# Long cross layers: scores and value products as three rounded products instead of plain fp32

**Trace summary.** One profiled execution on the slowest core, in us unless ns is written; L12 is line 12 of the kernel. 1 busy time (PEld: TensorE's weight loads), 2 busy tenths in 40 slices (PEclk: granted clock), 3 DMA queues, 4 the chain that ended last, 5 costly groups with the idle time before them and its releaser, 6 DMA issues.

```text
span 2218.2 us, 38240 instructions
## 1 busy us (share of the span) xinstructions
PE 2194.0 (99%) x16015; PEld 2041.3 (92%) x16015; DVE 1434.2 (65%) x1682; ACT 1073.9 (48%) x1320; POOL 118.8 (5%) x206
## 2 busy tenths in 40 slices
PE   9999999999999999999999999999999999999998
PEld 8989899888989989998999989998998999988997
DVE  6885655577656555566876676556556776677555
ACT  4554444357454444443656454444443465455442
POOL 3300000020000000000011000000000012000000
PEclk9999999999999999999999999999999999999999
DMA  8756555674645665565554665565565554565553
GB/s 245 220 181 209 168 183 190 200 203 151 209 152 183 197 225 173 191 218 187 169 163 136 204 205 171 190 219 180 190 200 196 181 172 155 162 217 173 191 181 123
DMA packets 349595, 413.92 MB, mean 187 GB/s; under 512 B 12013, under 2 KB 281513, under 8 KB 349297
## 3 DMA queue, kind: packets, MB, share of 16 engines
q1 hardware_dynamic: 339232, 377.19, 52.7%
q0 software_dynamic: 10192, 34.29, 5.1%
HBM read 406.44 MB, written 5.00 MB: 185 GB/s over the span
## 4 chain that ended last, share of the span: by engine, by line
PE 94%; DVE 3%; ACT 1%; issue 1%; DMA 0%; POOL 0%; DVEq 0%; ACTq 0%
PE bank L361 94%; ACT wh L1306 1%; DVE qkT L2167 0%; DVE wl L1881 0%; DVE x L1997 0%; DVE z L1992 0%; DMA rx<-rs 0%; PE bank L1267 0%; DVE stat L1956 0%; DVE z L1954 0%; DVE en_l L1881 0%; ACT em_h L1306 0%; DVE qkT L2165 0%; DVE mm_ L2206 0%; DVE cm L2204 0%
## 5 line engine op out<-in xcount | busy, mean ns | idle before, releaser
L1881 DVE TENSOR_TENSOR wl<-raw,wh 128x2048 fp32r<-128x2048 f32 (+2 forms) x344 | 759.1, 2212 | 498.7 <-ACT wh L1306 419.5
L361 PE MATMUL bank<-xl,wh 128*128 128x256 f32 x3144 | 877.8, 279 | 5.4 <-issue 4.0
L361 PE MATMUL bank<-xh,wl 128*128 128x256 f32 x3144 | 871.6, 277 | 0.0
L361 PE MATMUL bank<-xh,wh 128*128 128x256 f32 x3144 | 871.5, 277 | 0.0
L1306 ACT ACTIVATE wh<-raw 128x2048 fp32r<-128x2048 f32 (+2 forms) x344 | 634.6, 1850 | 320.8 <-PE bank L361 297.9
L361 PEld LDWEIGHTS bank<-xl,wh 128*128 128x128 f32 x3144 | 590.5, 188 | 12.9 <-issue 10.7
L361 PEld LDWEIGHTS bank<-xh,wl 128*128 128x128 f32 x3144 | 590.4, 188 | 0.6
L361 PEld LDWEIGHTS bank<-xh,wh 128*128 128x128 f32 x3144 | 590.2, 188 | 0.2
L361 PE MATMUL bank<-wl,hh 128*128 128x512 f32 x528 | 206.2, 390 | 0.0
L361 PE MATMUL bank<-wh,hh 128*128 128x512 f32 x528 | 205.7, 390 | 0.0
L361 PE MATMUL bank<-wh,hl 128*128 128x512 f32 x528 | 205.7, 390 | 0.0
(11 more groups left out here) (396 smaller groups left out, 3147.9 us busy)
## 6 DMA issues: line engine op xcount, KB each, us to landing
raw<-in_ffn_w_in SPq DMA_DIRECT2D x80, 1024.0 KB, 5.2
raw<-in_w_mix_in SPq DMA_DIRECT2D x56, 1024.0 KB, 5.2
raw<-in_ffn_w_gu SPq DMA_DIRECT2D x40, 1024.0 KB, 5.2
raw<-in_ffn_w_out SPq DMA_DIRECT2D x40, 1024.0 KB, 5.1
raw<-in_ffn_w_down SPq DMA_DIRECT2D x20, 1024.0 KB, 5.1
raw<-in_mem_wkv SPq DMA_DIRECT2D x16, 1024.0 KB, 5.4
raw<-in_even_w_in SPq DMA_DIRECT2D x12, 1024.0 KB, 5.9
raw<-in_w_branch SPq DMA_DIRECT2D x24, 512.0 KB, 3.6
```

The source lines that it names most:

```text
L361: ins = pe.transpose(o, a, b) if transpose else pe.matmul(o, a, b, start=start, stop=stop)
L1881: dve.tensor_tensor(part_of(t, 1)[:, half:], raw_tile(t)[:, half:], part_of(t, 0)[:, half:].bitcast(F32), ALU.subtract).then_inc(sig("w_lo ...
```

**Starting point.**

| | us |
|---|---|
| median of 3 runs | 2221.16 (2218.44 to 2223.59) |
| the profiled execution's own time | 2219.97 |
| its span in the profile | 2218.2 |
| PE busy | 2194.0 (99%) |
| PE weight loads busy | 2041.3 (92%) |
| VectorE (DVE) busy | 1434.2 (65%) |
| ScalarE (ACT) busy | 1073.9 (48%) |
| chain that ended last | PE 94%, DVE 3%, ACT 1% |

**Task.**

```python
def memory_cross_attention(x, mem, wq, wkv, wo):
    B_, S, _ = x.shape
    M = mem.shape[1]                                   # 256
    q = (x @ wq).reshape(B_, S, X_HEADS, X_HEAD_DIM) * (X_HEAD_DIM ** -0.5)
    k, v = jnp.split(mem @ wkv, 2, axis=-1)
    k = k.reshape(B_, M, X_HEADS, X_HEAD_DIM)
    v = v.reshape(B_, M, X_HEADS, X_HEAD_DIM)
    p = jax.nn.softmax(jnp.einsum('bshd,bmhd->bhsm', q, k).astype(jnp.float32), axis=-1)
    o = jnp.einsum('bhsm,bmhd->bshd', p.astype(v.dtype), v)
    return o.reshape(B_, S, D_MODEL) @ wo
```

**Change tried.** In the two long cross layers the fp32 score and value matmuls become `three` rounded products each. Queries, keys, values and transposed probabilities are each written as a rounded high part by ScalarE and a remainder by VectorE; both read the same PSUM bank, which is free only after both (`frees=2`). The value copies move from VectorE to ScalarE. The new remainders lie in buffers idle at that time (`oh`, `ol`, the bytes of `z` and of `logit`). VectorE waits in `rounded` for ScalarE's copy before it subtracts.

```diff
 PE, cross:
-proj_T(("xq", j, n), [wq[:, n * S:n * S + S]], KC, xh, xl)
+proj_T(("xq", j, n), [wq[:, n * S:n * S + S]], KC, xh, xl, frees=2)
...
-mm(o[:, tb * S:tb * S + S], xq[:, c * t + i, tb * P:tb * P + P], xk[:, c * t + i, :],
-   i == 0, i == c - 1, ("S", unit[0] + t) if tb == 1 and i == c - 1 else None)
+k, tok = c * t + i, slice(tb * P, tb * P + P)
+three(o[:, tb * S:tb * S + S], xq_r[:, k, tok], oh[:, k, tok],
+      xk_r[:, k, :], ol[:, k, :], i == 0, i == c - 1,
+      ("S", unit[0] + t) if tb == 1 and i == c - 1 else None)
...
-mm(o[:, i * S:i * S + S], xv[:, kb, (c * u + i) * P:(c * u + i + 1) * P],
-   probT[:, u % 2, kb * S:kb * S + S], kb == 0, kb == 1,
-   ("O", unit[0] + u) if i == c - 1 and kb == 1 else None)
+f, q = slice((c * u + i) * P, (c * u + i + 1) * P), slice(kb * S, kb * S + S)
+three(o[:, i * S:i * S + S], xv_r[:, kb, f], z_r[:, kb, f],
+      probT_r[:, u % 2, q], logit_r[:, u % 2, q], kb == 0, kb == 1,
+      ("O", unit[0] + u) if i == c - 1 and kb == 1 else None)
 ACT:
+value_high(j + 1, 0)     # activation(xv_r <- bank, Copy), before the keys; half 1 after x_to_T
-act.activation(probT[:, g % 2, :], o[:, :], ACT.Copy)
+act.activation(dst[:, g % 2, :], o[:, :], ACT.Copy)     # dst = probT_r
 DVE, end of the layer before:
-free(name, dve.tensor_copy(xv[:, t, half * 512:half * 512 + 512], o[:, :]))
+value_low(j + 1, 0)
+for n in range(2 * c):
+    name = ("xk", j + 1, n)
+    k = slice(2 * n, 2 * n + 2)
+    free(name, dve.tensor_tensor(ol[:, k, :], two(rounded(name)[:, :]), xk_r[:, k, :], ALU.subtract))
+x_to_T(j + 1)
+value_low(j + 1, 1)
+def rounded(name):
+    o = get(name)
+    dve.wait_ge(bank_free[where[name][0]], where[name][3] - 1)
+    return o
+def value_low(j, half):
+    for t in range(TB):
+        name = ("xv", j, t, half)
+        f = slice(half * 512, half * 512 + 512)
+        free(name, dve.tensor_tensor(z_r[:, t, f], rounded(name)[:, :], xv_r[:, t, f], ALU.subtract))
 DVE, softmax, step t:
 normalise(unit[0] + t - 1, biased)
 ...
 neg_max(unit[0] + t, biased)
+if beside:
+    beside(t)
+if not biased and 2 <= t < n_units + 2:
+    g = unit[0] + t - 2
+    name = ("T", g)
+    free(name, dve.tensor_tensor(logit_r[:, g % 2, :], rounded(name)[:, :],
+                                 probT_r[:, g % 2, :], ALU.subtract))
 ...
 after(t - 4)
 DVE, cross:
+def query_low(n):
+    name = ("xq", j, n)
+    k = slice(2 * n, 2 * n + 2)
+    free(name, dve.scalar_tensor_tensor(oh[:, k, :], two(rounded(name)[:, :]), float((c * P) ** -0.5),
+                                        xq_r[:, k, :], ALU.mult, ALU.subtract))
+def beside(t):
+    if t < c:
+        query_low(t + c)
+for n in range(c):
+    query_low(n)
 split_to(ring_tile(where[("S", base)][2] + PARTS - 1))
-softmax(4, False, after)
+softmax(4, False, after, beside)
```

More of the change, by code:

```diff
@@ L92, in program @@
     x = sb("x", [P, TB, D])
+    st = ExitStack()
+    z_r = sb("z_r", [P, TB, D], F32R, st)
+    st.close()
     z = sb("z", [P, TB, D])
@@ L121, in program @@
     st.close()
+    st = ExitStack()
+    sb("gap_prob", [P, 1024], F32, st)
+    probT_r = sb("probT_r", [P, 2, 512], F32R, st)
+    logit_r = sb("logit_r", [P, 2, 512], F32R, st)
+    st.close()
     prob = sb("prob", [P, 2, 512])
@@ L148, in program @@
     xv = sb("xv", [P, TB, D], F32, st)
+    st.close()
+    st = ExitStack()
+    sb("gap_xq", [P, 32 + 2 * KC * S + TB * D], F32, st)
+    xq_r = sb("xq_r", [P, KC, S], F32R, st)
+    xk_r = sb("xk_r", [P, KC, S], F32R, st)
+    xv_r = sb("xv_r", [P, TB, D], F32R, st)
     st.close()
@@ L457, in proj_T, with proj_N @@
             owed[0] += 1
-        def proj_N(names, W, c0, width, k_total, sh, sl, steps=None, ring="work"):
+        def proj_N(names, W, c0, width, k_total, sh, sl, steps=None, ring="work", frees=1):
             per = min(TILE // width, k_total)
@@ L465, in proj_N @@
                     for name in names:
-                        take(name, ring)
+                        take(name, ring, frees)
                 o = [ps[where[name][0]] for name in names]
@@ L689, in values @@
                 proj_N([("xv", j, t, half) for t in range(TB)], wkv, 512 * c + half * 512, 512, KC, mh, ml, [k0],
-                       "acc" if half == c - 1 else "work")
+                       "acc" if half == c - 1 else "work", c)
             if c == 2:
@@ L695, in cross_kv @@
             for n in range(2 * c):
-                proj_T(("xk", j, n), [wkv[:, n * S:n * S + S]], KC, mh, ml)
+                proj_T(("xk", j, n), [wkv[:, n * S:n * S + S]], KC, mh, ml, frees=c)
             if c == 1:
@@ L736, in single_cross, with transposed_probs @@
             out_proj(j, wo, 4, oh, ol, need=lambda k: await_parts(base + k), ordered=opening)
-        def transposed_probs(u, src):
+        def transposed_probs(u, src, frees=1):
             pe.wait_ge(sig("prob_ready"), unit[0] + u + 1)
             name = ("T", unit[0] + u)
-            o = take(name)
+            o = take(name, frees=frees)
             for kb in range(TB):
@@ L763, in cross @@
                     u = t - 2
-                    transposed_probs(u, lambda tb, kb: prob[:, u % 2, tb * S + kb * P:tb * S + kb * P + P])
+                    transposed_probs(u, lambda tb, kb: prob[:, u % 2, tb * S + kb * P:tb * S + kb * P + P], 2)
                 if t < 4:
-                    await_read(("xq", j, t if c == 2 else t // 2))
+                    await_read(("xq", j, t))
                     o = take(("S", unit[0] + t))
@@ L769, in cross @@
                         for i in range(c):
-                            mm(o[:, tb * S:tb * S + S], xq[:, c * t + i, tb * P:tb * P + P], xk[:, c * t + i, :],
-                               i == 0, i == c - 1, ("S", unit[0] + t) if tb == 1 and i == c - 1 else None)
+                            k, tok = c * t + i, slice(tb * P, tb * P + P)
+                            three(o[:, tb * S:tb * S + S], xq_r[:, k, tok], oh[:, k, tok],
+                                  xk_r[:, k, :], ol[:, k, :], i == 0, i == c - 1,
+                                  ("S", unit[0] + t) if tb == 1 and i == c - 1 else None)
                 if t < c:
-                    proj_T(("xq", j, t + c), [wq[:, (t + c) * S:(t + c + 1) * S]], KC, xh, xl)
+                    proj_T(("xq", j, t + c), [wq[:, (t + c) * S:(t + c + 1) * S]], KC, xh, xl, frees=2)
                 if c == 2 and t == 5:
@@ L1376, in out_proj @@
                 c = cross_of(SUB[j + 1][1], 0)[4]
+                if c == 2:
+                    value_high(j + 1, 0)
                 for n in range(2 * c):
@@ L1379, in out_proj, with value_high @@
                     o = get(name)
-                    free(name, act.activation(xk[:, 2 * n:2 * n + 2, :], two(o[:, :]), ACT.Copy))
+                    free(name, act.activation((xk_r if c == 2 else xk)[:, 2 * n:2 * n + 2, :], two(o[:, :]), ACT.Copy))
                 x_to_T(j + 1)
+                if c == 2:
+                    value_high(j + 1, 1)
+        def value_high(j, half):
+            for t in range(TB):
+                name = ("xv", j, t, half)
+                o = get(name)
+                free(name, act.activation(xv_r[:, t, half * 512:half * 512 + 512], o[:, :], ACT.Copy))
         def exps(g, src, dst, k0=0):
@@ L1389, in exps, with probs_T @@
             return ins
-        def probs_T(g, look=PARTS - 1):
+        def probs_T(g, look=PARTS - 1, rounded=False):
             name = ("T", g)
             o = get(name, look)
-            free(name, act.activation(probT[:, g % 2, :], o[:, :], ACT.Copy))
+            dst = probT_r if rounded else probT
+            free(name, act.activation(dst[:, g % 2, :], o[:, :], ACT.Copy))
         def softmax(n_units, biased, after, beside=None):
@@ L1400, in softmax @@
                 if 2 <= t < n_units + 2:
-                    probs_T(unit[0] + t - 2)
+                    probs_T(unit[0] + t - 2, rounded=not biased)
                 if t < n_units:
@@ L1463, in query @@
                 o = get(name)
-                free(name, act.activation(xq[:, 2 * n:2 * n + 2, :], two(o[:, :]), ACT.Copy,
+                free(name, act.activation(xq_r[:, 2 * n:2 * n + 2, :], two(o[:, :]), ACT.Copy,
                                           scale=float((c * P) ** -0.5)))
@@ L2006, in out_proj, with softmax @@
                 c = cross_of(SUB[j + 1][1], 0)[4]
[L2007 to L2014, removed]
-                        free(name, dve.tensor_copy(xv[:, t, half * 512:half * 512 + 512], o[:, :]))
-        def softmax(n_units, biased, after):
+                if c == 2:
+                    value_low(j + 1, 0)
[4 more added lines that the diff above has]
+                x_to_T(j + 1)
+                if c == 2:
+                    value_low(j + 1, 1)
+        def rounded(name):
+            o = get(name)
+            dve.wait_ge(bank_free[where[name][0]], where[name][3] - 1)
+            return o
+        def value_low(j, half):
+            for t in range(TB):
+                name = ("xv", j, t, half)
```

(3 more changed lines are left out.)

**Forecast.** The prediction took TensorE to bound the kernel, 99% busy with 94% of the chain of waits. Saved products (-5.3 us) plus waits, 2 x (2.1 + 0.4 + 1.0), gave +1.7 us, so 2222.9 us, range 2216 to 2229.

**After the run.** The edit hardly moved the run time (+0.16%).

The changed kernel takes 2224.32 us (median of 20 runs) against 2219.88 us before (20 runs): a ratio of 1.0016, 95% interval 1.0009 to 1.0023, so 2 to 5 us slower. The forecast was 2222.9 us.

What follows compares the result with a forecast made beforehand.

Steps and rivals of the forecast that it cites:

- What was saved: Score and value blocks, both long cross layers: three rounded products per fp32 matmul save 0.33 us a block, 5.3 us on TensorE.
- The wait for head 1: After scores 2 in each layer: TensorE waits some 2.1 us because VectorE normalises head 1 behind the last query's remainder.
- The copy of that query: Before head 1's normalisation: the last query is copied only at 222.09 to 222.69, ahead of its remainder on VectorE.
- The wait of the second value product: At that product in each layer: TensorE waits about 0.4 us for its probabilities' remainder.
- The wait of the output projection: At its start in each layer: about 1.0 us, as head 2's remainder now comes before the output's remainder on VectorE.
- The sum: Over both long cross layers: -5.3 us of products plus 2 x (2.1 + 0.4 + 1.0) of waits gives +1.7 us.

**Why the prediction was right in direction and short in size.**

**The main cause.** The change makes the kernel slower because TensorE, which sets the time, gets new waits on VectorE that are longer than the work it saves, and because its clock falls behind one of them. In a long cross layer TensorE now waits 1.89 us for the normalised probabilities of head 1: VectorE takes the last query's remainder, and a weight remainder of 2.29 us, before it normalises them. With the remainders of the last two queries moved further back in VectorE's list and nothing else changed, the normalisation of head 1 comes ahead of that weight remainder too, and the kernel took 2216.99 us, against 2221.89 us for the changed kernel and 2219.85 us for the kernel before on the same chip.

**What was saved.** The prediction took 0.33 us for each of 16 blocks of scores or values, 5.3 us. The trace of the changed kernel at full clock has the value product of head 0 like this, 638.11 - 636.69 = 1.42 us, where four fp32 matmuls had taken 1.73 us:

```profile
636.69 0.28 PE L375 MATMUL bank<-logit_r,xv_r 128*128 128x256 f32 x1
...
638.11 0.60 PE L375 MATMUL bank<-ident,prob 128*128 128x128 f32 x4
```

So 0.31 us a block, 4.9 us in all: nearly right. The Trainium skill, page FP8 and Floating Point Precision, section TensorE Precision Notes, gives true fp32 four passes through the array; the trace agrees roughly, with 0.43 us for a fp32 matmul against 0.12 us for a rounded one, 3.7 to 1. Three products in place of one fp32 matmul thus saved less than a fifth of a block.

**The wait for head 1.** Forecast 2.1 us a layer, measured 1.89 us, and for the reason that was given: the weight remainder, then the query's remainder, then the normalisation. The copy of that query, which the forecast also put in this path, ended at 219.87 us, well before the weight remainder (221.53), and cost nothing.

**The wait of the second value product.** Forecast 0.4 us, for the remainder of its probabilities. In the changed kernel it isn't there: the value product of head 1 followed the transposition in front of it with no wait in the list. With the query remainders moved back, and so without the wait for head 1, it showed, with 0.31 us in each layer: the longer wait had covered it.

**The wait of the output projection.** Forecast 1.0 us a layer, measured 0.86 us where the clock held. With the output's remainder also taken ahead of the transposed probabilities' the kernel went from 2216.99 to 2214.81 us, and no wait was listed there any more.

**The step that failed.** The sum priced a wait at its own length, as if TensorE went on behind it at its old pace. In each of two traces of the changed kernel the clock fell to half behind one of the two waits for head 1: rounded products 0.21 us apart and not 0.12 us. From the layer's first score product to the second output product behind its last value product that layer took 34.42 us, and the other, with the same wait at full clock, 33.08 us: 1.34 us more, nearly as much as the forecast loss of 1.7 us for both layers. (The wait of the output projection behind it was 0.25 us shorter for it, 0.61 and not 0.86 us.) With the wait filled by 15 needless products the clock stayed at full speed in both layers (33.08 and 33.10 us), and the kernel took 2219.74 us. Against the kernel before the two stretches lose 0.95 us without the clock, less than forecast, and 2.27 us with one fall.

**What was luck.** The forecast priced the waits at 7.0 us for both layers, and at full clock they were 5.5 us; it put nothing down for the clock. The two errors work against each other. And it started from 2221.16 us, the median of the three runs it had, where 20 runs gave 2219.88: so 2222.9 us is only 1.4 us off the first measurement, though its change of 1.7 us is 2.7 us short of the measured 4.4 us.

**What stays open.** The changed kernel was measured twice. The second time it lost 2.0 us (2221.89 against 2219.85 us; 0 to 4 us by its interval), which fits the 0.95 us of the stretches and about one fall of the clock. The first time it lost 4.4 us (2224.32 against 2219.88 us; 2 to 5 us), and the clock doesn't explain that: even the four of those 20 executions with the highest mean clock, 0.999, which in the traces goes with no fall, took 2222.46 to 2223.06 us, where the second time such executions took 2220.37 to 2221.04 us. The only trace of the first measurement is its fastest execution, 2220.70 us, so where those 2 us went is not shown.

**What to carry to other kernels.**

When TensorE sets the time, cheaper products pay only if the helper engine's list still hands everything over in time: place each added instruction by when its result is wanted, not beside the one it resembles. Here the same instructions gave 2221.89 us in one order of VectorE's list and 2214.81 us in another. And price an idle stretch of TensorE above its length, since the clock may fall behind it: here 1.34 us on top of a wait of 1.89 us, in two of four cases.

**What the runs showed of the hardware.**

TensorE was at work up to the wait of 1.89 us, and behind it its granted clock went from 2.4 to 1.2 GHz in two of four cases: in one execution it fell in the first layer and held in the second, in another the other way round, with waits of 1.89 and 1.90 us. The slow stretch cost the layer 1.34 us. It isn't bound to this wait: between the two layers, behind a wait of 1.61 us that the change does not touch, the clock fell in two of the six traces, and from there to the next transposition of the memory it was 14.41 and 14.40 us, against 12.8 us in the four where it held, the kernel before among them. With 15 products put into the wait of 1.89 us the clock held in both layers. The page TensorE: Matmul & The Clock Gate of the Trainium skill (Part 1) describes the clock as two states, half and full, set by how busy TensorE has been, and calls the number of slow matmuls at a kernel's start run-variable. The traces agree on the two states, with 0.21 and 0.12 us between starts; here it was whether and where the clock fell that changed from run to run.
